# Experts ranked on the chip, one fixed-width block for each rank, and spill blocks

### What does this kernel compute?

```python
def moe_swiglu(x, w_router, wg, wu, wd):
    xt = x.reshape(bsz * L, D)                                   # 520 x 1024
    probs = jax.nn.softmax((xt @ w_router).astype(jnp.float32), axis=-1)
    top_p, top_i = lax.top_k(probs, TOP_K)                       # 2 of 8
    top_p = top_p / jnp.sum(top_p, axis=-1, keepdims=True)
    gates = jnp.einsum('tk,tke->te', top_p, jax.nn.one_hot(top_i, N_EXP, ...))
    for e in range(N_EXP):                                       # 1024 -> 1408 -> 1024
        out = out + gates[:, e:e + 1] * swiglu(xt, wg[e], wu[e], wd[e])
```

### Which lines change?

The experts are ranked by their number of rows. The expert of rank r gets one block of width `WIDTHS[r]` at a fixed place in `slots_hbm`; its rows over that width go to spill blocks of 128 rows behind. The eight ranked blocks are written out one after the other, without a loop; the spill blocks, as many as the data need and up to seven, run in the loop of before. Blocks of 128 have no part over 128, neither in transposes nor in transfers. The rows are transposed to features in four groups of two tiles. All of this takes a longer computation in the routing part.

```diff
-SLOTS = 144
-REST = SLOTS - P
-MAXB = (2 * T - NEXP) // SLOTS + NEXP
-Q_PLE1 = Q_MOE + MAXB * PER_E
+WIDTHS = (176, 160, 152, 144, 136, 128, 128, 128)
+FIRST_ROW = [sum(WIDTHS[:n]) for n in range(NEXP + 1)]
+SPILL = P
+MAXS = max((2 * T - sum(w + 1 for w in WIDTHS[:j])) // SPILL + j for j in range(1, NEXP)
+           if 2 * T > sum(w + 1 for w in WIDTHS[:j]))
+NBLK = NEXP + MAXS
+Q_PLE1 = Q_MOE + NBLK * PER_E
...
-                S(dve.tensor_scalar(block5, parts["iota"][0:8, 0:5], float(SLOTS), n_e, ALU.mult, ALU.is_lt))
+                S(dve.tensor_scalar(key, n_e, float(NEXP), parts["index"][0:8, :], ALU.mult, ALU.subtract))
+                S(dve.tensor_scalar(keys, ident[0:8, 0:8], key, None, ALU.mult), nb_ready)
+                dve.wait_ge(bs_mm.sem, bs_mm.at(1))
+                S(dve.tensor_scalar(ahead, ps[0][0:8, 40:48], key, None, ALU.is_gt))
+                S(dve.tensor_reduce(rank, ahead, AX.X, ALU.add))
+                S(dve.tensor_scalar(at_rank, parts["iota"][0:8, 0:8], rank, None, ALU.is_equal))
+                S(dve.tensor_tensor(plan16.rearrange("p (a r) -> p a r", a=2), at_rank.unsqueeze(1).broadcast_to([8, 2, NEXP]),
+                                    parts["plan"][0:8, :].rearrange("p (a r) -> p a r", a=2), ALU.mult))
+                S(dve.tensor_reduce(cap_base, plan16.rearrange("p (a r) -> p a r", a=2), AX.X, ALU.add))
+                cap, base = cap_base[:, 0:1], cap_base[:, 1:2]
+                S(dve.tensor_tensor(over, n_e, cap, ALU.subtract))
+                S(dve.tensor_scalar(block5, parts["iota"][0:8, 0:5], float(SPILL), over, ALU.mult, ALU.is_lt))
                 S(dve.tensor_reduce(blocks, block5, AX.X, ALU.add), nb_ready)
...
+                S(dve.tensor_scalar(POS, CUM, cap, jump, ALU.is_gt, ALU.mult))
+                S(dve.scalar_tensor_tensor(out=POS, in0=CUM, scalar=base, in1=POS, op0=ALU.add, op1=ALU.add))
...
-        XG_GROUPS = ((0, 3), (3, 3), (6, 2))
+        XG_GROUPS = ((0, 2), (2, 2), (4, 2), (6, 2))
...
+        def slots_to_features(pe, j, k=None):
+
+            w = width(j)
             for g, (f0, n) in enumerate(XG_GROUPS):
-                if g == 2:
-                    pe.wait_ge(xg_cp.sem, xg_cp.at(1) + nth)
+                if g >= 2:
+                    pe.wait_ge(xg_cp.sem, xg_cp.at(g - 1) + count(4, j, k))
                 for f in range(n):
                     cols = slice((f0 + f) * P, (f0 + f + 1) * P)
-                    pe.transpose(xg_psum(g, f)[:, 0:P], XIN[:, cols], ident)
-                    mm = pe.transpose(xg_psum(g, f)[:, P:SLOTS], XIN_REST[:, cols], ident[0:REST, 0:REST])
+                    dst = xg_psum(j, g)[:, f * w:(f + 1) * w]
+                    mm = pe.transpose(dst[:, 0:P], XIN[:, cols], ident)
+                    if w > P:
+                        mm = pe.transpose(dst[:, P:w], XIN_REST[0:w - P, cols], ident[0:w - P, 0:w - P])
                 mm.then_inc(xg_tr.sem, 1)
...
                 slots_to_features(pe, 0)
-                used = pe.value_load(expert_of[0:1, MAXB:MAXB + 1], min_val=1, max_val=MAXB)
-                with pe.Fori(0, MAXB) as k:
+                for j in range(NEXP):
+                    expert(j, None)
+                used = pe.value_load(expert_of[0:1, NBLK:NBLK + 1], min_val=0, max_val=MAXS)
+                with pe.Fori(0, MAXS) as k:
                     with pe.If(k < used):
...
+                        expert(NEXP, k)
                     with pe.Else():
                         pe.drain()
-                        skip(pe, [(slab_used, PER_E), (xg_tr, 3), (yo_tr, 2)])
+                        skip(pe, [(slab_used, PER_E), (xg_tr, 4), (yo_tr, 2)])
```

More of the change, by code:

```diff
@@ L1445, in build_program @@
         for name, width in (("sel8", 1024), ("selp", 512), ("last", P), ("ssdmask", P), ("glamask", P),
-                            ("reset128", SEQ), ("reset32", SEQ), ("alpha", 256), ("router", 64), ("reset8", 40), ("iota", P), ("index", 1), ("before", NEXP)):
+                            ("reset128", SEQ), ("reset32", SEQ), ("alpha", 256), ("router", 64), ("reset8", 40), ("iota", P), ("index", 1), ("before", NEXP), ("plan", 2 * NEXP)):
             parts[name] = Dm[:, col8:col8 + width]
@@ L2078, in build_program @@
         token_gate = [small[:, 540 + 5 * n:545 + 5 * n] for n in range(2)]
-        n_e, blocks, slot0, end_e = [small[0:8, 551 + n:552 + n] for n in range(4)]
-        block_cmp, block5 = small[0:8, 560:560 + MAXB], small[0:8, 600:605]
+        n_e, blocks, jump, end_e, key, rank, over, first = [small[0:8, 551 + n:552 + n] for n in range(8)]
+        block_cmp, block5 = small[0:8, 560:560 + MAXS], small[0:8, 600:605]
+        keys, ahead, at_rank, plan16 = [small[0:8, 612 + 8 * n:620 + 8 * n + 8 * (n == 3)] for n in range(4)]
+        cap_base = small[0:8, 652:654]
         U_TOK = lambda tt: A[:, 1024 * tt:1024 * (tt + 1)]
[L2082 to L2089, removed]
+        XIN, XIN_REST = A[:, 5120:6144], A[:, 6144:7168]
+        XG = lambda w, f, n=1: A[:, 7168 + f * w:7168 + (f + n) * w]
+        YT = lambda w, m: A[:, 8576 + m * w:8576 + (m + 1) * w]
+        YO, YO_REST = A[:, 9984:11008], A[:, 11008:12032]
+        GATE_DIAG = lambda n, tt: A[:, 12032 + (NT * n + tt) * P:12032 + (NT * n + tt + 1) * P]
+        HK = lambda w, f: B[:, f * w:(f + 1) * w]
+        PICKED = lambda n, tt: U_TOK(tt) if n == 0 else B[:, 2048 + 1024 * tt:2048 + 1024 * (tt + 1)]
+        TMPH = lambda w, m: C[:, WIDTHS[0] * (m % 2):WIDTHS[0] * (m % 2) + w]
         row_t = lambda n: B[0:8, 2048 + n * T:2048 + (n + 1) * T]
@@ L2125, in _ @@
                 pe.wait_ge(nb_ready.sem, nb_ready.at(1))
-                bs_mm.on(pe.matmul(ps[0][0:8, 40:41], parts["before"][0:8, :], blocks, start=True, stop=True))
+                bs_mm.on(pe.matmul(ps[0][0:8, 40:48], ones[0:8, 0:8], keys, start=True, stop=True))
                 pe.wait_ge(nb_ready.sem, nb_ready.at(2))
-                pe.matmul(ps[0][0:1, 64:64 + MAXB], ones[0:8, 0:1], block_cmp, start=True, stop=True)
+                pe.matmul(ps[0][0:1, 56:64], parts["index"][0:8, :], at_rank, start=True, stop=True)
+                bs_mm.on(pe.matmul(ps[0][0:8, 48:49], parts["before"][0:8, :], blocks, start=True, stop=True))
+                pe.wait_ge(nb_ready.sem, nb_ready.at(3))
+                pe.matmul(ps[0][0:1, 64:64 + MAXS], ones[0:8, 0:1], block_cmp, start=True, stop=True)
                 pe.matmul(ps[0][0:1, 80:81], ones[0:8, 0:1], blocks, start=True, stop=True)
@@ new lines, in _ @@
+                S(dve.tensor_reduce(blocks, block5, AX.X, ALU.add), nb_ready)
+                S(dve.tensor_tensor(first, cap, base, ALU.add))
+                dve.wait_ge(bs_mm.sem, bs_mm.at(2))
+                S(dve.tensor_tensor(end_e, ps[0][0:8, 48:49], blocks, ALU.add))
+                S(dve.tensor_scalar(jump, ps[0][0:8, 48:49], float(SPILL), float(FIRST_ROW[-1]), ALU.mult, ALU.add))
+                S(dve.tensor_scalar(block_cmp, parts["iota"][0:8, 0:MAXS], end_e, None, ALU.is_ge), nb_ready)
@@ L2196, in _ @@
                       pos_ready if n else None)
-                S(dve.tensor_scalar(expert_of[0:1, 0:MAXB], ps[0][0:1, 64:64 + MAXB], float(NEXP - 1), None, ALU.min))
-                S(dve.tensor_copy(expert_of[0:1, MAXB:MAXB + 1], ps[0][0:1, 80:81]))
+                S(dve.tensor_copy(expert_of[0:1, 0:NEXP], ps[0][0:1, 56:64]))
+                S(dve.tensor_scalar(expert_of[0:1, NEXP:NBLK], ps[0][0:1, 64:64 + MAXS], float(NEXP - 1), None, ALU.min))
+                S(dve.tensor_copy(expert_of[0:1, NBLK:NBLK + 1], ps[0][0:1, 80:81]))
             @block.gpsimd
@@ L2221, in moe_src, with moved, count, transfers @@
             return i["w_moe_dn"][bass.ds(e * (KD * P) + (n - 2 * KE) * P, P), :]
[L2223 to L2228, removed]
-        XG_GROUPS = ((0, 3), (3, 3), (6, 2))
-        xg_psum = lambda g, n=0: ps[0][:, 512 * (g % 2) + n * SLOTS:512 * (g % 2) + (n + 1) * SLOTS]
+        width = lambda j: WIDTHS[j] if j < NEXP else SPILL
+        def moved(j):
+            return 32 if width(j) > P else 16
+        def count(per, j, k):
+            return per * j if k is None else per * j + per * k
+        def transfers(j, k):
+            done = sum(moved(n) for n in range(j))
+            return done if k is None else done + moved(j) * k
+        def rests(j):
+            return 2 * sum(width(n) > P for n in range(j))
+        def slot_rows(j, k, first, n):
+            if k is None:
+                row = FIRST_ROW[min(j, NEXP)] + first
+                return slots_hbm[row:row + n, :]
+            return slots_hbm[bass.ds(k * SPILL + FIRST_ROW[-1] + (j - NEXP) * SPILL + first, n), :]
+        hid_psum = lambda w, m, s: ps[m % 2][:, 512 * s:512 * s + w]
+        yt_psum = lambda w, m: ps[2][:, 512 * (m % 2):512 * (m % 2) + w]
+        XG_GROUPS = ((0, 2), (2, 2), (4, 2), (6, 2))
+        def xg_psum(j, g):
+            return ps[0][:, 512 * (g % 2):512 * (g % 2) + 2 * width(j)]
         def skip(e, counts):
@@ L2235, in skip, with slots_in, copy_features @@
```

(201 more changed lines are left out.)

14 lines of the change are left out of this document (6 added, 8 removed).

### What does the profiler show before the change?

How to read it: one execution, slowest core, us unless ns; L and a number is a source line. 1 busy time by engine, 2 the same in 40 slices (tenths; PEclk the granted TensorE clock), 3 DMA queues, 4 the chain that set the end, 5 groups by cost and what they waited for, 6 DMA issues and landing times. The chain is left out here.

```text
span 2290.3 us, 35732 instructions
## 1 busy us (share of the span) xinstructions
PE 2060.7 (90%) x14944; PEld 1817.6 (79%) x14944; DVE 640.5 (28%) x1117; ACT 337.8 (15%) x650; POOL 123.2 (5%) x142
## 2 busy tenths in 40 slices
PE   6988996889999999899997669499999999999686
PEld 5866992678888888777885448389999999999665
DVE  5277656320000000227215861310110011100133
ACT  2552221000000000112211110111100111001021
POOL 0001214100000000000002000100000000000100
PEclk9998998899999999999997669689999999999888
DMA  8111001112222222222221100287778777787510
GB/s 324 65 56 53 4 4 42 48 63 77 80 73 73 93 72 72 73 72 85 70 77 62 56 21 19 75 287 238 261 244 285 261 243 258 242 287 259 197 33 38
DMA packets 70976, 282.89 MB, mean 124 GB/s; under 512 B 7952, under 2 KB 9104, under 8 KB 69600
## 3 DMA queue, kind: packets, MB, share of 16 engines
q1 hardware_dynamic: 63680, 255.43, 32.9%
q0 software_dynamic: 5040, 19.02, 2.2%
q10 hardware_dynamic: 2160, 7.03, 0.9%
HBM read 255.36 MB, written 26.10 MB: 123 GB/s over the span
## 5 line engine op out<-in xcount | busy, mean ns | idle before, releaser
L189 PE MATMUL ps<-normed,ring 128*128 128x260 f32 x3264 | 724.4, 384 | 0.0
L189 PEld LDWEIGHTS ps<-normed,ring 128*128 128x128 f32 x3264 | 622.4, 191 | 97.9 <-issue 2.8
L2305 PE MATMUL ps<-proj,ring 128*128 128x144 f32 x3168 | 392.3, 287 | 5.4 <-issue 4.9
L2305 PEld LDWEIGHTS ps<-proj,ring 128*128 128x128 f32 x3168 | 390.4, 191 | 7.8 <-issue 7.2
L2315 PE MATMUL ps<-wide,ring 128*128 128x144 f32 x1584 | 210.2, 292 | 0.0
L2315 PEld LDWEIGHTS ps<-wide,ring 128*128 128x128 f32 x1584 | 204.9, 196 | 1.1
L189 PE MATMUL ps<-proj,ring 128*128 128x260 f32 x640 | 151.7, 399 | 19.4 <-PEq L1039 8.4
L189 PEld LDWEIGHTS ps<-proj,ring 128*128 128x128 f32 x640 | 127.2, 200 | 41.6 <-issue 14.0
L189 PE MATMUL ps<-wide,ring 128*128 128x260 f32 x704 | 154.6, 383 | 0.9 <-DVE wide L1341 0.9
L189 PEld LDWEIGHTS ps<-wide,ring 128*128 128x128 f32 x704 | 133.8, 190 | 21.6 <-DVE wide L1341 1.3
L2381 DVE TENSOR_TENSOR wide<-temps,ps 128x144 f32<-128x144 f32 x99 | 30.1, 304 | 369.0 <-PE ps L2305 369.0
(11 more groups left out here) (445 smaller groups left out, 1890.2 us busy)
## 6 DMA issues: line engine op xcount, KB each, us to landing
ring<-in_w_moe_gu SPq DMA_DIRECT2D x198, 512.0 KB, 4.4
ring<-in_w_moe_dn SPq DMA_DIRECT2D x72, 704.0 KB, 5.8
ring<-in_w_gu SPq DMA_DIRECT2D x44, 512.0 KB, 3.4
ring<-in_w_in_cd SPq DMA_DIRECT2D x25, 512.0 KB, 3.6
ring<-in_w_in_ab SPq DMA_DIRECT2D x22, 512.0 KB, 3.5
ring<-in_w_dn SPq DMA_DIRECT2D x16, 704.0 KB, 4.1
ring<-in_w_ple SPq DMA_DIRECT2D x16, 640.0 KB, 4.0
slots_hbm<-wide POOLq DMA_DIRECT2D x1, 9216.0 KB, 30.1
```

The source lines that it names most:

```text
L189: mm = pe.matmul(dst[0:width, a:a + HALF], slab[:, k * width:(k + 1) * width], x[:, a:a + HALF], start=first and k == 0, stop=last and k = ...
L2305: mm = pe.matmul(hid_psum(m, s), slot(Q_MOE + 2 * m + s)[:, f * P:(f + 1) * P], XG(f), start=f == 0, stop=f == KD - 1)
```

### How fast was the old version?

| | |
|---|---|
| time, median of 3 | 2290.73 us (2287.18 to 2292.0) |
| span of the profiled execution | 2290.3 us |
| PE (TensorE matmul) busy | 2060.7 us, 90% |
| DVE (VectorE), ACT (ScalarE), POOL (GpSimd) busy | 640.5, 337.8, 123.2 us |
| expert blocks, first to last matmul | about 1497.7 to 2144.9 us |
| DMA in the 13 slices of 57 us that hold the blocks | 197 to 287 GB/s |
| most in any slice (the first) | 324 GB/s |

### What was predicted before the run?

TensorE was taken as the limit of the expert loop. The terms, 64 + 7 + 6 + 4 - 4 - 5, gave 72 us less, so 2218 us, range 2203 to 2256.

### Faster or slower?

Change in run time: -3.7%.

The changed kernel takes 2205.2 us (median of 4 runs, 2201.51 to 2206.07), the kernel before 2291.07 us beside it (4 runs). The ratio is 0.9626, 95% interval 0.9613 to 0.964: 86 us less.

The account below looks back on a forecast made before the run.

Parts of the forecast that it names:

- Eight blocks will do: Expert blocks: if the largest expert has at most 176 rows and later ranks fit, 1152 columns replace 1296, 64 us less.
- A column costs 0.45 us a block: Expert matmuls: each column of block width costs 528 x 0.85 ns = 0.45 us a block.
- Weight loads put no floor under 128: Expert matmuls: loading weights was taken to set no minimum time below 128 columns, judged from transposes giving way after 0.12 us.
- Stalls on weights, 5 us: 128-wide blocks: weights wanted in about 60 us instead of 70, some 300 GB/s; 5 us set against the gain.
- No part over 128 in three blocks, 6 us: Three blocks of 128: small transposes of some 0.16 and 0.11 us, eight of each a block, drop out; 6 us less.
- The loop's pauses, 4 us: Expert loop starts: eight pauses, 4.9 us together, mostly go; 4 us less.
- The ninth block's transposes and gaps, 7 us: Ninth expert block: its transposes and gaps go along with its columns, some 7 us less.
- The ranking, 4 us: Routing before the scatter: about 13 small serial vector operations, another TensorE round trip and a 520-column pass add 4 us.

### Why was the prediction right, and where its terms were off?

The kernel became 86 us faster (2291.1 to 2205.2; 72 less and 2218 were forecast, with a range of 2203 to 2256). The main cause: the expert with the most rows now fits its own block, so no ninth block runs, and TensorE, which limits this stage, pays by the sum of the block widths, 1152 columns instead of 1296. Three kernels show it. With all eight ranked widths put back to 144, so that one expert needs a spill block again and everything else of the change stays, the kernel took 2282.6 us, 77 of the 86 us given back; leaving out that spill block as well brought 2221.8, so the block itself is 61 us. With all eight widths at 176, no ninth block either but 256 columns more, it took 2330.3 us, slower than before.

Step by step:

- *Eight blocks will do.* Right. That nine blocks of 144 had run told that one expert was over 144 rows and seven not; that the largest had at most 176 and that the ranks behind would all fit was a guess, and the most important one: one expert over its width would have cost some 60 us. The number of matmul instructions afterwards (4224, eight times 528) confirmed it; no row of the trace before shows it, so here the prediction also had luck.
- *A column costs 0.45 us a block.* Right. 256 more columns in all (eight widths of 176) cost 120 us behind the routing, where 0.44 us each and 7 us for the transposes of the part over 128 in three more blocks give 120.
- *Weight loads put no floor under 128.* Wrong for narrower blocks, nearly right for the widths used. Computing only 96 of the 128 columns in the last three blocks took 2208.9 us, no less than the 2205.2 of the change, and a matmul the same 112 ns, where 96 columns by themselves need 80. With only half of each weight tile used as well (64 weight columns, and so half of the output rows), it fell to 84 ns and the kernel to 2168.7 us. The rows that I had read as no floor, transposes that gave way after 0.12 and 0.11 us, could not tell: they moved 128 columns, for which the columns (107 ns by the 0.833 ns each) and the floor (112) are too close. In the changed kernel the floor cost little. Between 136 and 160 columns a matmul takes 3 ns more than its columns alone, and at 128 some 5: 2 to 3 ns on each of the 1584 matmuls of the three narrow blocks, about 4 us in all by this estimate. The Trainium skill, on the page TensorE: Matmul & The Clock Gate, section LDWEIGHTS, gives a load as its number of columns over 1.2, in ns; by this an estimate for 128 columns is 107 ns. The measured 112 agrees within 5 ns.
- *Stalls on weights, 5 us.* Mis-sized, it was none. At 298 GB/s in a 128-wide block TensorE never waited for the ring. The 324 GB/s that the 5 us were set by, the mean of the best slice of 57 us, was no ceiling: with the half weight tiles, and so shorter matmuls, the stream ran at 402 GB/s over 40 us, and only then did TensorE wait, 3.5 us in all.
- *No part over 128 in three blocks, 6 us.* Mis-sized: about 9 to 10 us. From one block's feature transposes to the next a 144-wide block in straight-line code takes 71.65 us and a 128-wide one 61.64; 16 columns are 7.0 of the 10.0 us between them, which leaves 3.0 us a block with the cost of the floor already taken off. The eight feature transposes fell from 3.4 to 1.4 us, not only by the small transposes themselves (eight of 0.16, 1.3 us) but also since the big ones give way after 0.12 us and not after 0.26; and these blocks have no slab at a lowered clock behind their transposes.
- *The loop's pauses, 4 us.* The pauses of 0.6 us at each turn did go, but nothing was left of it: a 144-wide block takes 71.65 us in straight-line code and took 71.68 on average in the loop. The slab of 22 matmuls behind the feature transposes takes 1.6 us longer when its mean granted clock falls to 0.61 to 0.65. That was met in five of nine blocks in the loop and in seven of eight with all widths at 144 in straight-line code. A loop turn with it took 72.5 us, so like for like the straight line is 0.8 us faster a block. Why the clock falls more often there was not tried.
- *The ninth block's transposes and gaps, 7 us.* 8 us: 71.7 less 63.4 for its columns. The last block also transposes the rows of a block that does not run, and that has become cheaper by some 3.6 us as well: 2.0 us for the transposes and 1.6 for the slab behind them, which no longer runs at a lowered clock. The prediction had no term for this.
- *The ranking, 4 us.* The chain to the scatter grew by 3.3 us; from the scatter to the first expert matmul it takes 1.5 us more. Together 4.8 us.
- *What was not in the sum.* The profiled execution after reached the routing 6 us earlier, in code that nobody changed, more than half of it by 40 matmuls at a better granted clock (20.2 instead of 23.8 us busy). Seven profiles of kernels with the same program up to there reach it between 1454 and 1462 us. Behind that point the two profiles differ by 81 us. The terms as measured, 71.7 for the ninth block, 3.6 for the last block's transposes and some 10 for the three blocks of 128, less 4.8 for the ranking, give 80 of them. So by these profiles 6 of the 14 us between the forecast 72 and the measured 86 are not an effect of the change; whether the medians hold them in the same measure was not shown.

### What carries over to other kernels?

Where TensorE limits, a padded batch is paid by its padding: sort by size and give each rank its own width, if the largest can be kept from a second block. Before narrowing a tile further, look for the pitch of a matmul with as many weight columns as moving ones: for float32 with 128-column weights it was 112 ns at 128 columns and the same at 96. Padding under that width could not be taken back by a narrower block here. And a sum of terms should be checked against code that did not change, which moved by 6 us here.

### What did the runs show of the hardware?

- A float32 matmul with a fresh 128x128 weight tile had the same pitch, 112 ns, at 96 and at 128 columns; with a 128x64 tile, 96 columns and 64 output rows 84 ns.
- The weight stream reached 402 GB/s at a DMA share of 1.00 over 40 us; at 298 GB/s, and a share of 0.85, there was not one wait for it.
- Eight 128-row transposes that alternate with 16-row ones took 3.4 us, alone 1.4 us. After such alternating ones the mean granted clock fell to 0.61 to 0.65 for a slab of 22 matmuls (4.4 instead of 2.7 us for 144 columns) in seven of seven cases in one kernel, five of nine in another and two of four in a third (there after small ones of 16 and 8 rows, and not of 32 and 24); after transposes of 128 rows alone it stayed at 1.00.
